# Gate and up projections of a two-layer hybrid encoder as seven quarter products each

## The chip, the cores and the metric

The kernel runs on one core of one Trainium2 chip. The metric is the device time of one execution in microseconds (us). The engines that matter are TensorE (PE, matrix products; its weight loads are listed apart as PEld), VectorE (DVE), ScalarE (ACT) and GpSimd (POOL). SyncE (SP) issues the weight transfers.

## The reference

528 tokens (16 learned meta tokens and 512 inputs) of width 1024 go through two layers. Everything is float32. A layer is attention and a pooling mixer, then a gated MLP; this case is about the MLP.

```
for l in range(DEPTH):                       # 2 layers
    xn = rms_norm(h, attn_norm_g[l])
    ... attention, pooling mixer ...
    h = h + concat([attn, pool]) @ w_out[l]              # 1024 x 1024

    xn = rms_norm(h, ffn_norm_g[l])
    g = causal_dwconv(xn @ w_gate[l], conv_w[l], conv_b[l])   # 1024 x 2816, 3 taps over tokens
    h = h + (gelu(g) * (xn @ w_up[l])) @ w_down[l]            # 1024 x 2816, 2816 x 1024
return h[:, 16:]
```

## The kernel before

Activations lie transposed: the 128 partitions are features, and the 528 tokens run along the free axis, so `h` is 8 tiles of 128 x 528. To keep float32 accuracy every operand is split into a rounded part and the rest: `x = x_hi + x_lo`, `w = w_hi + w_lo`. A product is three matmuls: w_hi x_hi, w_hi x_lo, w_lo x_hi. The RMS factor `rinv` of a token is applied to the result, the gain to `x`.

Weights arrive in units of 1024 rows x 256 columns (2048 elements in each partition). A unit goes through these steps: SP loads `raw[s]` (two slots, s = unit mod 2) once the split of the unit two before it has finished; ACT writes `w_hi[s]` (`split_hi`, L337) once PE has finished with the unit two before; DVE writes `w_lo[s]` (`split_lo`, L348); PE waits for that.

`dense` (L443) is the matmul helper: for each of 8 row tiles k, three products, each as two matmuls of 264 tokens (two halves, two PSUM banks). In the second layer the up and down projections compute only the 512 real tokens, as one matmul of 512. So one output tile of 128 features is 48 matmuls of 264, or 24 of 512.

The MLP loop takes 11 pairs per layer. A pair is one gate unit and one up unit, or four output tiles `gate0, gate1, up0, up1` in PSUM slots 2, 3, 0, 1. Per pair, DVE scales the gate tiles out of PSUM (`scaled`, L1078), splits two units, runs two convolution taps per tile (L1274, L1277), scales the up tiles (L1078, or L1284 in the second layer), and makes `m_lo` (L1292). ACT makes the last tap (L984), gelu (L989) and `m_hi` (L993), and reloads its function table twice. POOL multiplies gelu by up (L764). `m_hi` and `m_lo` keep all 22 tiles. The down projection then takes 4 groups of two output tiles, each over three weight units of 8, 8 and 6 row tiles, and adds once per output tile to `h` (L1248, L1245).

Before the MLP come 8 `out` tiles; after each pair of them DVE adds to `h`, ACT writes `x_hi` (L778) and squares, DVE writes `x_lo` (L1033) and sums squares (L1046). The first gate tile follows at once, waiting for each `x_lo[k]`; a column mean (L453) then gives `rinv` (L817, L818).

Each engine runs its own instruction stream in program order; all order between engines is by semaphores. All order is written out by hand.

Of the kernel before, what the change touches and what calls it, by code (L numbers as in the profile page):

```python
# [31 lines left out]
P = 128  # L32
# [5 lines left out]
UC = 2 * P  # L38
# [10 lines left out]
U_DOWN = U_FFN + 2 * FI  # L49
DOWN_K = [(0, 8), (8, 16), (16, FT)]  # L50
UNITS = U_DOWN + len(DOWN_K) * (D_MODEL // UC)

# [11 lines left out]
class Psum:  # L64
# [7 lines left out]
    def __init__(self):  # L72
# [8 lines left out]
        order += [("gate0", 2), ("gate1", 3), ("up0", 0), ("up1", 1)] * FI  # L81
        order += [(f"down{t}", (2 + t) % 4) for t in range(KT)]
# [18 lines left out]
def build_trunk(nc, x, meta_tokens, attn_norm_g, w_in, q_norm_g, k_norm_g, sinks, w_pool, pool_scale,  # L101
# [5 lines left out]
    with ExitStack() as ctx:  # L107
# [29 lines left out]
        with ExitStack() as sc:  # L137


            q_rot = sb(sc, "q_rot", [P, N_KV_HEADS, NB, 2 * CHUNK])  # L140
# [10 lines left out]
            mix_hi = sb(sc, "mix_hi", [P, KT, L], f32r)  # L151
            mix_lo = sb(sc, "mix_lo", [P, KT, L], f32r)
# [19 lines left out]
        with ExitStack() as sc:  # L172
            m_hi = sb(sc, "m_hi", [P, FT, L], f32r)
            m_lo = sb(sc, "m_lo", [P, FT, L], f32r)
            gate = [sb(sc, f"gate{c}", [P, 2 + L]) for c in range(2)]
            conv = [sb(sc, f"conv{c}", [P, L]) for c in range(2)]
            up = [sb(sc, f"up{c}", [P, L]) for c in range(2)]
            cpar = sb(sc, "cpar", [P, 4, 2])
# [24 lines left out]
        down_used = sem("down_used")  # L203
# [32 lines left out]
        dve_par, dve_rot, dve_attn, dve_ffn = sem("dve_par"), sem("dve_rot"), sem("dve_attn"), sem("dve_ffn")  # L236
        pool_run, pool_rot, act_log = sem("pool_run"), sem("pool_rot"), sem("act_log")
# [68 lines left out]
        def last_user_done(l, unit, i=0):


            old = unit - 2
            if old < 0:  # L310
                if old + UNITS == UNITS - 1:
                    name = f"down{KT - 1}"
                    return filled[ps.slot(name)], ps.before_last_layer(name, l) + 1
                return down_used, l * KT + 1
            if old >= U_DOWN:
                j, n = divmod(old - U_DOWN, 3)
                if n < 2:
# [8 lines left out]
            return filled[ps.slot(name)], ps.before(name, l, i) + 1  # L326


        def split_hi(act, l, unit, i=0, half=None):
# [11 lines left out]
        def split_lo(dve, l, unit, i=0, half=None):  # L341
# [3 lines left out]
            s, t, nk = unit % 2, slot_turn(l, unit, i), unit_rows(unit)  # L345
# [20 lines left out]
        def _(sp):  # L366
# [9 lines left out]
            def load(l, unit, src, i=0):  # L376

                s, n = unit % 2, unit_rows(unit)
                parts = [(raw[s][:, a:a + n // 2], src[:, a:a + n // 2]) for a in (n // 2, 0)]
                sp.wait_ge(lo_split[s], slot_turn(l, unit, i) + 1)  # L380
                for dst, part in parts:
                    sp.dma_start(dst, part).then_inc(raw_loaded[s], 16)

            for l in range(DEPTH):
# [10 lines left out]
                sp.wait_ge(lo_split[s], slot_turn(l, U_POOL) + 1)  # L395
# [5 lines left out]
                for j in range(D_MODEL // UC):  # L401
                    load(l, U_OUT + j, wo[:, :, j * UC:(j + 1) * UC])
                with sp.Fori(0, FI) as i:
                    load(l, U_FFN, wg[:, :, bass.ds(i * UC, UC)], i)
                    load(l, U_FFN + 1, wu[:, :, bass.ds(i * UC, UC)], i)
                for j in range(D_MODEL // UC):
                    for n, (a, b) in enumerate(DOWN_K):
                        load(l, U_DOWN + 3 * j + n, wd[:, a:b, j * UC:(j + 1) * UC])
# [11 lines left out]
        def _(pe):  # L420
# [37 lines left out]
            pe.sem_inc(down_used, 1)  # L458
# [25 lines left out]
            for l in range(DEPTH):  # L484
# [19 lines left out]
                project("k", U_KV, ready=lambda k: pe.wait_ge(xlo_ready, l * (2 * KT) + (k + 1)))  # L504
# [136 lines left out]
                with pe.Fori(0, 2) as i:  # L641
                    for t in range(4):
                        s, unit = open_slot(f"out{t}", l, i), U_OUT + t // 2
                        if t % 2 == 0:
                            pe.wait_ge(lo_split[unit % 2], slot_turn(l, unit, i) + 2)
                        dense(s, unit % 2, (t % 2) * P, rows, mix_hi, mix_lo, ready=mixed if t == 0 else None)\
                          .then_inc(filled[s], 1)


                def mlp_tiles(i, ready=None):  # L650
                    for n, name in enumerate(("gate0", "gate1", "up0", "up1")):
                        s, unit = open_slot(name, l, i), U_FFN + n // 2
                        if n % 2 == 0:
                            pe.wait_ge(lo_split[unit % 2], slot_turn(l, unit, i) + 2)
                        dense(s, unit % 2, (n % 2) * P, eight, x_hi, x_lo, ready=ready if n == 0 else None,
                              real=n >= 2 and l + 1 == DEPTH).then_inc(filled[s], 1)
                        if n == 0 and ready is not None:
                            column_mean("ffn_norm", l, all_mean, sumsq, sq_added,
                                        l * (2 * (KT - 1)) + 2 * (KT - 1))

                mlp_tiles(0, ready=lambda k: pe.wait_ge(xlo_ready, l * (2 * KT) + (KT + k + 1)))
                with pe.Fori(1, FI) as i:
                    mlp_tiles(i)
                with pe.Fori(0, 2) as i:
                    for j in range(2):
                        for n, (a, b) in enumerate(DOWN_K):
                            unit = U_DOWN + 3 * j + n
                            for c in range(2):
                                name = f"down{2 * j + c}"
                                s = open_slot(name, l, i) if n == 0 else ps.slot(name)  # L670
# [98 lines left out]
        def _(act):  # L769
# [33 lines left out]
            for k in range(KT):  # L803
                square(0, 0, k)
# [554 lines left out]
```

## Time and profile before

| what | value |
|---|---|
| median of 3 runs | 1100.65 us (1100.14 to 1100.99) |
| the profiled execution's own time | 1100.07 us |
| its span, first to last instruction | 1098.3 us |
| PE busy | 1064.2 us, 97% |
| PE weight loads | 1001.0 us, 91% |
| DVE busy | 522.4 us, 48% |
| ACT busy | 471.3 us, 43% |
| POOL busy | 123.3 us, 11% |
| matmuls | 7668 |
| granted TensorE clock, mean | 0.988 of 2.4 GHz |

Busy time is the time in which at least one instruction of the engine runs. A matmul's own duration overlaps with its neighbours', so the pace of PE is read from the distance between starts, or from a stretch divided by its matmuls.

### The profile page before, as it was taken

How to read it: one execution, taken by the hardware profiler on the slowest of the kernel's cores; microseconds unless marked ns; L12 is line 12 of the kernel's file. 1: busy time of each engine (PE TensorE's matmuls, PEld its weight loads, DVE VectorE, ACT ScalarE, POOL GpSimd, SP SyncE). 2: the span in 40 equal slices, each digit the busy share in tenths (PEclk: the TensorE clock that was granted, in tenths of full speed). 3: DMA queues.
4: the chain of work that ended last, by engine and by line, in shares of the span. 5: the costliest groups of instructions: out<-in, count | busy, mean ns of one | idle time of the engine just before them, and what ended most of it. 6: DMA issues, size and time to landing. Idle time of an engine off the chain costs nothing.

```text
span 1098.3 us, 18457 instructions
## 1 busy us (share of the span) xinstructions
PE 1064.2 (97%) x7668; PEld 1001.0 (91%) x7668; DVE 522.4 (48%) x690; ACT 471.3 (43%) x662; POOL 123.3 (11%) x121
## 2 busy tenths in 40 slices
PE   6998899999999999999999989999999999999997
PEld 6897799999999999999999978999988999888886
DVE  5667645545445545232336576455455544532221
ACT  5775435444444444122237664364344543421110
POOL 1262000111000111000003510000001100000000
PEclk9989999999999999999999899999999999999999
DMA  6311222322322322323321112223223232233212
GB/s 201 103 49 40 77 77 77 103 89 77 114 76 76 105 86 70 103 78 105 104 78 49 39 40 97 96 77 108 84 76 114 77 111 80 76 106 106 72 61 77
DMA packets 93518, 94.30 MB, mean 86 GB/s; under 512 B 3392, under 2 KB 91800, under 8 KB 93480
## 3 DMA queue, kind: packets, MB, share of 16 engines
q1 hardware_dynamic: 92768, 93.01, 26.4%
q0 software_dynamic: 400, 0.58, 0.2%
q8 instruction: 27, 0.44, 0.2%
q10 hardware_dynamic: 312, 0.18, 0.1%
q14 instruction: 11, 0.09, 0.0%
HBM read 91.65 MB, written 2.10 MB: 85 GB/s over the span
## 4 chain that ended last, share of the span: by engine, by line
PE 82%; ACT 8%; DVE 7%; issue 1%; DMA 1%; SPq 0%; POOL 0%; DVEq 0%; ACTq 0%; POOLq 0%
PE slot L443 80%; ACT probs L919 3%; ACT w_hi L337 1%; DVE nmax L1170 1%; DMA x_in<-in_x 1%; ACT rot_s L844 1%; DVE ms_work L1121 1%; DVE probs L1189 1%; DVE w_lo L348 1%; DVE mix_lo L1205 0%; ACT x_hi L778 0%; DVE den L1181 0%; DVE sumsq L1046 0%; DVE sink_arg L1175 0%; ACT pool_hi L852 0%
## 5 line engine op out<-in xcount | busy, mean ns | idle before, releaser
L443 PE MATMUL slot<-x_hi,w_hi 128*128 128x264 f32 (+1 forms) x1552 | 364.1, 302 | 5.4 <-DVE x_lo L1033 2.7
L443 PE MATMUL slot<-x_lo,w_hi 128*128 128x264 f32 (+1 forms) x1552 | 361.0, 300 | 0.0
L443 PE MATMUL slot<-x_hi,w_lo 128*128 128x264 f32 (+1 forms) x1552 | 360.2, 299 | 0.0
L348 DVE TENSOR_TENSOR w_lo<-raw,w_hi 128x2048 fp32r<-128x2048 f32 (+2 forms) x87 | 194.6, 2237 | 247.6 <-ACT w_hi L337 247.6
L337 ACT ACTIVATE w_hi<-raw 128x2048 fp32r<-128x2048 f32 (+3 forms) x89 | 160.8, 1806 | 260.8 <-PE slot L443 259.5
L443 PEld LDWEIGHTS slot<-x_hi,w_hi 128*128 128x128 f32 x1552 | 254.4, 190 | 17.4 <-DVE u_sb L1152 3.9
L443 PEld LDWEIGHTS slot<-x_lo,w_hi 128*128 128x128 f32 x1552 | 253.0, 190 | 7.3
L443 PEld LDWEIGHTS slot<-x_hi,w_lo 128*128 128x128 f32 x1552 | 252.6, 191 | 7.4
L443 PE MATMUL slot<-m_hi,w_lo 128*128 128x264 f32 (+1 forms) x528 | 140.7, 321 | 0.0
L443 PE MATMUL slot<-m_hi,w_hi 128*128 128x264 f32 (+1 forms) x528 | 140.4, 320 | 0.0
L443 PE MATMUL slot<-m_lo,w_hi 128*128 128x264 f32 (+1 forms) x528 | 140.3, 320 | 0.0
L764 POOL TENSOR_TENSOR up<-up,conv 128x528 f32<-128x528 f32 (+1 forms) x44 | 57.6, 1310 | 577.1 <-ACT conv L989 542.3
L984 ACT ACTIVATE conv<-gate,cpar 128x528 f32<-128x528 f32 (+1 forms) x44 | 36.2, 823 | 151.4 <-DVE gate L1078 151.4
L443 PEld LDWEIGHTS slot<-m_lo,w_hi 128*128 128x128 f32 x528 | 87.6, 188 | 7.9
L443 PEld LDWEIGHTS slot<-m_hi,w_lo 128*128 128x128 f32 x528 | 87.4, 188 | 7.6
L443 PEld LDWEIGHTS slot<-m_hi,w_hi 128*128 128x128 f32 x528 | 87.6, 188 | 7.4
L1078 DVE TENSOR_TENSOR gate<-slot,rinv 128x528 f32<-128x528 f32 x44 | 31.1, 708 | 113.6 <-PE slot L443 113.3
L989 ACT ACTIVATE conv<-conv 128x528 f32<-128x528 f32 (+1 forms) x44 | 28.1, 640 | 73.7 <-DVE conv L1277 73.7
L443 PE MATMUL slot<-mix_hi,w_lo 128*128 128x264 f32 x256 | 52.1, 285 | 0.0
L443 PE MATMUL slot<-mix_hi,w_hi 128*128 128x264 f32 x256 | 52.1, 285 | 0.0
L443 PE MATMUL slot<-mix_lo,w_hi 128*128 128x264 f32 x256 | 51.9, 284 | 0.0
L1248 DVE TENSOR_TENSOR h<-slot,h 128x528 f32<-128x528 f32 x24 | 16.9, 706 | 54.5 <-PE slot L443 54.0
(142 smaller groups left out, 931.3 us busy)
## 6 DMA issues: line engine op xcount, KB each, us to landing
raw<-in_w_gate SPq DMA_DIRECT2D x44, 512.0 KB, 4.6
raw<-in_w_up SPq DMA_DIRECT2D x44, 512.0 KB, 4.4
raw<-in_w_down SPq DMA_DIRECT2D x32, 512.0 KB, 4.3
raw<-in_w_in SPq DMA_DIRECT2D x19, 512.0 KB, 4.9
raw<-in_w_out SPq DMA_DIRECT2D x16, 512.0 KB, 4.5
raw<-in_w_down SPq DMA_DIRECT2D x16, 384.0 KB, 3.6
x_in<-in_x SPq DMA_DIRECT2D x4, 512.0 KB, 7.7
out<-y_out SPq DMA_DIRECT2D x8, 256.0 KB, 3.0
```

The lines of the kernel that those rows point to most:

```text
L337: ins = nc.scalar.activation(w_hi[s][:, a:b], raw[s][:, a:b], ACT.Copy)
L348: ins = nc.vector.tensor_tensor(w_lo[s][:, a:b], raw[s][:, a:b], w_hi[s][:, a:b].bitcast(f32), ALU.subtract)
L443: ins = nc.tensor.matmul(out_part, w[ws][:, r, cols], a[:, k, tokens], start=first and n == 0 and w is w_hi and a is a_hi, stop=end and w ...
L764: nc.gpsimd.tensor_tensor(up[c][:, t0:], up[c][:, t0:], conv[c][:, t0:], ALU.mult)\
L844: ins = nc.scalar.activation(rot_s[to:to + 32], sine[fr:fr + 32], ACT.Copy)
L919: ins = nc.scalar.activation(probs[:, y, t, 0:nk], slot[s][:, t // 2, col], ACT.Exp, bias=nm[:, y, t:t + 1], scale=q_scale[:, b, t // 2, t ...
L984: nc.scalar.activation(conv[c][:, t0:], gate[c][:, 2 + t0:], ACT.Identity, bias=cpar[:, 3, c:c + 1], scale=cpar[:, 2, c:c + 1]).then_inc(t ...
L989: nc.scalar.activation(conv[c][:, t0:], conv[c][:, t0:], ACT.Gelu).then_inc(gelu_ready, 1)
L1078: nc.vector.tensor_tensor(tok(dst), halves(s), tok(rinv[:]), ALU.mult).then_inc(evac[s], 1)
L1121: rot.link(nc.vector.reciprocal(ms_work[:], ms_work[:]))
L1170: ch.link(nc.vector.tensor_reduce(nmax[:, y].rearrange("p (a t) -> p a t", a=2), view, op=ALU.max, axis=AX.X, negate=True))
L1248: nc.vector.tensor_tensor(tok(h[:, k]), halves(s), tok(h[:, k]), ALU.add).then_inc(evac[s], 1)
```

## The change

The gate and up units are computed by a seven-product scheme. The 1024 x 256 weight unit is seen as 2 x 2 blocks: rows 0 to 511 and 512 to 1023 (h), columns 0 to 127 and 128 to 255 (c). The activations are seen as 2 x 2 blocks too: features 0 to 511 and 512 to 1023, tokens in two halves of 264 (`width`; 258 in the second layer, for tokens 12 to 527, gate and up alike). Seven products P1 to P7 of 128 x 512 by 512 x width replace the eight. Each is 4 row tiles x 3 matmuls = 12 matmuls, so a unit has 84 matmuls of 264 or 258.

- Operands of the weights, in elements per partition of a unit: plain blocks are split into high and low part (operand 1: 1024, operand 4: 512). Four sums or differences of blocks, which POOL writes to `w_sum` with four `tensor_tensor` instructions of 512 elements (`operand_sums`), are split too (operands 2 and 3: 1024 each). That is 3584 elements where a unit had 2048. ACT makes the high parts (`operand_hi`), DVE the low parts (`operand_lo`).
- Operands of the activations: built once per layer behind the `out` tiles (`t_sums`, `t_low` on DVE, `t_hi` on ACT).
- Accumulation: P6 and then P7 go on adding in the bank of P1, P3 in the bank of P5. ACT copies the bank to SBUF after P1, P5, P6 and P4 (`save`, four per unit, 264 elements); DVE adds each of four output blocks from one saved copy and one bank (`add_block`, four per unit). PE waits for a save before it goes on in that bank.
- The gate tile is scaled by `rinv` in SBUF (`scale_gate`). The up tile is not scaled; the down result is, so each down tile takes two DVE instructions (`add_down`).
- The middle activations are kept for a third of the pairs (4, 4 and 3). After each third comes its part of the down projection (8, 8 and 6 row tiles, all 8 output tiles), added to `h` each time: 24 tiles per layer are added instead of 8.
- The `out` tiles are taken in the order 0, 4, 1, 5, 2, 6, 3, 7, and their weights loaded as 128-column pieces.
- The last tap is an ACT Copy with a scale, its bias moved into gelu. All loops of the out, MLP and down stages are written out.

```diff
-                with pe.Fori(1, FI) as i:
-                    mlp_tiles(i)
...
+CHUNKS = [(0, 4), (4, 8), (8, FI)]
+PRODUCTS = {"P1": ("ext", 0, "ext", 0, 1), "P2": ("ext", 1, "ext", 1, 1), "P3": ("base", 2, "ext", 2, 3),
+            "P4": ("ext", 2, "base", 3, 4), "P5": ("base", 0, "base", 0, 2), "P6": ("base", 1, "base", 1, 2),
+            "P7": ("base", 3, "base", 2, 3)}
+ORDER = ("P1", "P5", "P2", "P6", "P3", "P4", "P7")
+FIRST_ORDER = ("P1", "P5", "P2", "P4", "P6", "P3", "P7")
...
+                def product(name, unit, kks, first, last):
+                    f, s = ffn_turn(l, unit), unit % 2
+                    wk, wn, tk, tn, ready = PRODUCTS[name]
+                    pe.wait_ge(opnd_lo, 4 * f + ready)
+                    if first and name in ("P6", "P3", "P7"):
+                        pe.wait_ge(prod_saved, 4 * f + save_order(f).index({"P6": "P1", "P3": "P5", "P7": "P6"}[name]) + 1)
...
+                    for kk in kks:
+                        for n, (w, t) in enumerate(((0, 0), (0, 1), (1, 0))):
+                            ins = nc.tensor.matmul(dst, w_op[w][:, wn, kk], t_op[t][:, tn, kk, 0:width], ...)
...
+                            else:
+                                pe.wait_ge(block_added, 4 * (f - 1))
+                            if unit > U_FFN:
+                                for name in ORDER:
+                                    product(name, unit, range(4), True, True)
+                                continue
+                            pe.wait_ge(tlo_ready, 3 * (4 * l + 3))
+                            for name in FIRST_ORDER[0:4]:
+                                product(name, unit, range(3), True, False)
+                            pe.wait_ge(tlo_ready, 3 * (4 * l + 4))
...
+                def operand_sums(unit):
...
+                    if f > 0:
+                        pool.wait_ge(opnd_lo, 4 * (f - 1) + 2)
+                    nc.gpsimd.tensor_tensor(w_sum[:, 0], a21, a22, ALU.add).then_inc(sum_ready, 1)
+                    pool.wait_ge(sum_ready, 4 * f + 1)
+                    nc.gpsimd.tensor_tensor(w_sum[:, 1], w_sum[:, 0], a11, ALU.subtract).then_inc(sum_ready, 1)
+                    pool.wait_ge(sum_ready, 4 * f + 2)
+                    if f > 0:
+                        pool.wait_ge(opnd_lo, 4 * (f - 1) + 3)
+                    nc.gpsimd.tensor_tensor(w_sum[:, 2], a12, w_sum[:, 1], ALU.subtract).then_inc(sum_ready, 1)
+                    nc.gpsimd.tensor_tensor(w_sum[:, 3], a21, a11, ALU.subtract).then_inc(sum_ready, 1)
```

The order within one unit on ACT: `operand_hi` 1 of the next unit, save of the first product; in an up unit the last tap of tile 0; `operand_hi` 2, second save; in an up unit the tap of tile 1; `operand_hi` 3 and 4, third and fourth save; then, in a gate unit, `mixed_hi` (m_hi) of the pair before, and in an up unit gelu. On DVE: `add_block` 2 and 3 of the unit before; in an up unit `scale_gate` of tile 1; `operand_lo` 1; in an up unit `earlier_taps` of tile 0; `operand_lo` 2, `add_block` 0, `operand_lo` 3; in an up unit the taps of tile 1; `operand_lo` 4, `add_block` 1; in a gate unit `scale_gate` of tile 0 and `mixed_lo` (m_lo) of the pair before. A save waits for its product and for the blocks of the unit two before; `operand_hi` 1 and 4 wait for the weights in `raw` and for P2 or P4 of the unit two before, `operand_hi` 2 and 3 for `sum_ready` and P6 or P7 of that unit. SP loads a gate or up unit once all four `operand_lo` of the unit two before are done. `tap2` waits for `scale_gate`. Between two thirds, DVE does the four `operand_lo` of the next gate unit under the last down unit, and POOL the sums of the next units as soon as their weights have arrived.

## Rows read from the trace of the kernel before

**Rows 1.** The page: busy us, share of the span and instructions of each engine.

```profile
PE 1064.2 (97%) x7668; PEld 1001.0 (91%) x7668; DVE 522.4 (48%) x690; ACT 471.3 (43%) x662; POOL 123.3 (11%) x121
```

**Rows 2.** The chain that ended last: start us, us, engine, line, instructions.

```profile
125.75 54.09 PE slot L443 x438
...
180.73 392.46 PE slot L443 x3216
...
720.60 367.37 PE slot L443 x2064
```

**Rows 3.** One pair: us, then PE, PEld, DVE, ACT, POOL, clock, DMA, GB/s.

```profile
233.40:256.80 23.40, 23.40 (x193) 23.40 (x192) 11.57 (x13) 10.30 (x10) 2.66 (x2) 1.00 0.29 90
```

**Rows 4.** DVE timeline, gate0 in two pairs: start us, us, what [idle before].

```profile
304.13 0.71 DVE L1078 TENSOR_TENSOR gate<-slot,rinv 128x528 f32<-128x528 f32 x1 [5.17 <-PE slot L443]
...
327.62 0.71 DVE L1078 TENSOR_TENSOR gate<-slot,rinv 128x528 f32<-128x528 f32 x1 [5.17 <-PE slot L443]
```

**Rows 5.** DVE timeline in the second layer, gate0 in two pairs.

```profile
789.18 0.71 DVE L1078 TENSOR_TENSOR gate<-slot,rinv 128x528 f32<-128x528 f32 x1 [0.32 <-PE slot L443]
...
812.01 0.71 DVE L1078 TENSOR_TENSOR gate<-slot,rinv 128x528 f32<-128x528 f32 x1 [0.32 <-PE slot L443]
```

**Rows 6.** Timeline of PE, matmuls into one bank (a side projection).

```profile
81.41 0.28 PE L443 MATMUL slot<-x_lo,w_hi 128*128 128x264 f32 x1
...
81.89 0.28 PE L443 MATMUL slot<-x_hi,w_lo 128*128 128x264 f32 x1
```

**Rows 7.** DVE groups by form: count, busy us, mean ns, idle before.

```profile
L348 DVE TENSOR_TENSOR w_lo<-raw,w_hi 128x2048 fp32r<-128x2048 f32 x77 | 179.2, 2327 | 186.5 <-ACT w_hi L337 186.5
...
L1277 DVE SCALAR_TENSOR_TENSOR conv<-gate,cpar,conv 128x528 f32<-128x528 f32 x22 | 16.9, 769 | 0.8
...
L1292 DVE TENSOR_TENSOR m_lo<-up,m_hi 128x528 f32 x22 | 14.5, 696 | 0.0
...
L1152 DVE TENSOR_TENSOR u_sb<-slot,rinv 128x264 f32<-128x264 f32 x12 | 5.1, 428 | 0.4 <-PE slot L443 0.4
...
L1052 DVE TENSOR_TENSOR w_lo<-raw,w_hi 128x1024 fp32r<-128x1024 f32 x1 | 1.2, 1220 | 0.0
```

**Rows 8.** ACT groups by form.

```profile
L989 ACT ACT_TABLE_LOAD x22 | 28.2, 1283 | 0.4
...
L940 ACT ACTIVATE mix_hi<-slot 128x256 fp32r<-128x256 f32 x16 | 6.2, 387 | 4.9 <-PE slot L595 4.9
...
L337 ACT ACTIVATE w_hi<-raw 128x1024 fp32r<-128x1024 f32 x4 | 4.3, 1072 | 0.0
```

**Rows 9.** POOL groups by form.

```profile
L764 POOL TENSOR_TENSOR up<-up,conv 128x528 f32<-128x528 f32 x22 | 29.2, 1326 | 292.5 <-ACT conv L989 272.2 <-DVE up L1078 20.3
...
L734 POOL TENSOR_TENSOR q_rot<-rot_c,rot_s 128x512 f32<-128x512 f32 x8 | 11.7, 1460 | 0.0
...
L747 POOL TENSOR_TENSOR run_a<-u_sb 128x528 f32<-128x528 f32 x4 | 4.3, 1066 | 39.1 <-DVE u_sb L1152 39.1
```

**Rows 10.** Timeline of DVE where POOL also works.

```profile
56.85 3.42 DVE L348 TENSOR_TENSOR w_lo<-raw,w_hi 128x2048 fp32r<-128x2048 f32 x1
...
75.07 0.92 DVE L1175 TENSOR_TENSOR sink_arg<-nm,sink_all 128x4 f32<-128x4 f32 x1
76.15 0.43 DVE L1152 TENSOR_TENSOR u_sb<-slot,rinv 128x264 f32<-128x264 f32 x1 [0.16 <-PE slot L443]
```

**Rows 11.** Timeline of POOL in the same stretches.

```profile
56.27 1.84 POOL L729 TENSOR_TENSOR rot_c<-head,sq 128x528 f32<-128x528 f32 x1 [4.49 <-DVE k_dup L1131]
...
74.90 1.07 POOL L747 TENSOR_TENSOR run_b<-run_a 128x528 f32<-128x528 f32 x1
76.05 1.30 POOL L747 TENSOR_TENSOR run_a<-run_b 128x528 f32<-128x528 f32 x1
```

**Rows 12.** Timeline of ACT between the out tiles and the MLP loop.

```profile
180.77 0.70 ACT L817 ACTIVATE ms_work<-slot,eps 128x528 f32<-128x528 f32 x1 [1.64 <-PE slot L453]
...
182.78 0.65 ACT L818 ACTIVATE rinv<-ms_work 128x528 f32<-128x528 f32 x1
```

More of the change, by code:

```diff
@@ L80, in __init__ @@
         order += [(f"out{t}", (2 + t) % 4) for t in range(KT)] + [("ffn_norm", 0)]
-        order += [("gate0", 2), ("gate1", 3), ("up0", 0), ("up1", 1)] * FI
-        order += [(f"down{t}", (2 + t) % 4) for t in range(KT)]
+        order += [(f"down{c}_{t}", (2 + t) % 4) for c in range(len(CHUNKS)) for t in range(KT)]
         for name, slot in order:
@@ L650, in mlp_tiles @@
[L650 to L659, printed above, removed]
@@ L995, in _ @@
[L995 to L1003 removed]
+                width, (na, nb) = half_tokens(l)
@@ new lines, in _, with save @@
+                for kk in range(4):
+                    if kk < 2:
+                        split_hi(act, l, U_OUT + 2 + kk)
+                    if kk == 3:
+                        for n in range(1, 5):
+                            operand_hi(act, l, U_FFN, n)
+                    t_hi(kk)
+                t0 = N_META if l + 1 == DEPTH else 0
+                def save(f, n):
+                    s = f % 2
+                    if f >= 2:
+                        act.wait_ge(block_added, 4 * (f - 1))
+                    if f % FT == 0:
+                        act.wait_ge(*norm_added(l, 1, KT - 1))
+                    if f % FT == 1:
+                        act.wait_ge(evac[ps.slot("ffn_norm")], ps.before("ffn_norm", l) + 1)
+                    name = save_order(f)[n]
+                    act.wait_ge(prod_done, product_count(f, name))
+                    pair, half, n = {"P1": (0, 0, 0), "P5": (1, 0, 1), "P6": (0, 0, 2), "P4": (1, 1, 3)}[name]
+                    bank = slot[(2 if s == 0 else 0) + pair][:, half, 0:width]
+                    nc.scalar.activation(saved[s][n][:, 0:width], bank, ACT.Copy).then_inc(prod_saved, 1)
@@ new lines, in add_block @@
+                def add_block(f, kind, i, n):
+                    s, (c, half) = f % 2, divmod(n, 2)
+                    if n == 0 and i > 0:
+                        if kind == "gate":
+                            dve.wait_ge(conv_ready, l * FT + 2 * i)
+                        else:
+                            dve.wait_ge(mlo_ready, l * FT + 2 * i)
+                    dve.wait_ge(prod_done, product_count(f, ("P2", "P3", "P7", "P7")[n]))
+                    banks = [slot[2 if s == 0 else 0], slot[3 if s == 0 else 1]]
+                    u3, p2, p53 = [banks[m // 2][:, m % 2, 0:width] for m in range(3)]
+                    dve.wait_ge(prod_saved, 4 * f + save_order(f).index(("P1", "P6", "P4", "P6")[n]) + 1)
+                    in0, in1 = [(saved[s][m][:, 0:width], bank) for m, bank in ((0, p2), (2, p53), (3, u3), (1, u3))][n]
+                    cols = (na, nb)[half]
+                    if kind == "gate":
+                        dst = gate[c][:, 2 + cols.start:2 + cols.stop]
+                    else:
+                        dst = up[c][:, cols]
+                    nc.vector.tensor_tensor(dst, in0, in1, ALU.add).then_inc(block_added, 1)
```

612 lines of the change are left out of this document (434 added, 178 removed).

## The prediction, made before the changed kernel was run

> **What bounds the kernel now.** I read the page first: PE is busy in 97% of the span, no other engine in half of it [rows 1]. Then the chain of waits: in each layer one unbroken PE stretch covers nearly the whole MLP and part of what follows [rows 2]. The first, 392.46 us for 3216 matmuls of 264, is 122.0 ns each. These are 2064 of gate and up (2112 less the first tile's 48), 1056 of down and 96 of the next layer. The windows of a single pair show no gap in PE and the granted clock at 1.00, the upper level of 2.4 GHz, while DVE works 11.6 us, ACT 10.3 and POOL 2.7 of 23.4 [rows 3]. So the loop's time is the number of matmuls by their pace, and half of DVE's and ACT's time and most of POOL's is free. The reader should see that every matmul removed pays in full, as long as the operands come in time.
>
> The pace per pair, from gate0 to the next gate0: 327.62 - 304.13 = 23.49 us in layer one (192 matmuls of 264, 122.3 ns) [rows 4]; 812.01 - 789.18 = 22.83 in layer two (96 of 264 and 48 of 512) [rows 5]. That gives (22.83 - 96 x 0.1223) / 48 = 231 ns for 512 columns, so 0.438 ns a column, and 119.7 ns for the new width of 258.
>
> **Matmuls saved.** A pair becomes 2 x 84 = 168 matmuls: 168 x 122.3 = 20.55 us in layer one, 168 x 119.7 = 20.11 in layer two. Saved: 11 x (23.49 - 20.55) + 11 x (22.83 - 20.11) = 32.3 + 29.9 = 62.2 us. Two doubts about the pace. Twelve matmuls in a row now accumulate in one bank, where they alternated; the side projections of before do that too, four starts apart by 81.89 - 81.41 = 0.48 us, 120 ns each [rows 6]: no cost. And PE has a few waits every 12 matmuls, in code without loops. I charge 1 us for all of it; bounds 0 and, as a rival below, one matmul slot per product. Down stays at 1056 matmuls and 528 of 512.
>
> **Work added on the other engines, per pair.** DVE, with starts some 0.07 us closer than the durations: low operands 2 x (3 x 1.15 + 0.6 for the one of half the size) = 8.1; eight `add_block` of 264 at 0.40 = 3.2; two `scale_gate` 1.3 (as `m_lo`, two SBUF inputs); four taps 3.0; two `m_lo` 1.3. Sum 16.9, of a PE pair of 20.55 [rows 7]. ACT: high operands 2 x (3 x 1.07 + about 0.6, the same pace for 512) = 7.6; eight saves at 0.39 = 3.1; taps, gelu and `m_hi` 4.0; the table reloads, two of 1.28 per pair, go, as Copy replaces Identity, if Copy needs none, as the splits between them suggest; sum 14.7, and 17.3 if they stay [rows 8]. POOL: two multiplications at 1.33, some 2.6, and eight sums of 512. Nothing shows such a sum; the lower bound is the flat addition of 528 (1.066, so 1.03 for 512), the upper the one of 512 in blocks of 64 (1.46, disturbed ones included) [rows 9]. I take 1.1, nearer the flat one, since a sum's blocks are 128 long: 8.8, together 11.4. Each engine alone fits.
>
> **They do not fit side by side.** This is the point that decides. DVE's `w_lo` of 2048 started at 56.85 while POOL's multiplication ran until 58.11, and took 3.42 us, where the average is 2.33 [rows 7]: it stood still, then worked 60.27 - 58.11 = 2.16. A DVE instruction on four elements took 0.92 for the same reason, from 75.07 until POOL's addition ended at 75.97 [rows 10, 11]. Two engines that both read SBUF this way take turns by whole instructions. DVE's 13.7 us of such work per pair (all but `add_block`) and POOL's 11.4 make 25.1 us, more than PE's 20.55 and more than today's 23.49. Before, the same sum was 8 and 2.7.
>
> `add_block` has one input in PSUM. The row of such an instruction (76.15, 0.43 us as ever) under a POOL addition shows DVE undisturbed, but that addition took 1.30 instead of 1.07 [rows 10, 11]. The Trainium skill, SBUF — State Buffer, section Who interferes with whom, says that a DVE instruction with at most one SBUF input stays out of the shared pair; by that rule the sum stays at 25.1. By the 0.24 us that the row shows, eight of them would add up to 1.9: 27.0. DVE's row agrees with the rule, POOL's does not quite; I keep 25.1 as one bound.
>
> The other bound: a blocked instruction has its start-up behind it when its turn comes (2.16 against 2.33), so 0.10 to 0.13 saved, at up to 18 changes of turn per pair: 25.1 - 1.8 to 2.3 = 23. I take 23.3 us as what a pair wants when both engines always have work: 1.4 us per unit above PE's 10.3.
>
> **What the order absorbs.** Operands are made one unit ahead, so DVE may lag. The tightest path I find is in an up unit: DVE's last two blocks and `scale_gate` (about 2 us), ACT's tap, two high operands and save of P6 (2.8), due when P7 starts, 6 x 12 x 0.1223 = 8.8 us into the unit. So a lag up to 4 us is free. The ends of each third relieve: the first unit's operands are made beneath the down products, and the last two units need no sums (4.4 us each). In a third of 8 units the lag grows over five: 5 x 1.4 = 6.9, so PE loses 6.9 - 4 = 2.9. In one of 6 units it grows over three, 4.2: nothing. Bounds: at 25.1 per pair and no lag free, 11 and 7; at 22 a pair, 0.
>
> **The entry.** Before, the first gate tile follows out7 with no gap on PE. Now DVE must, after out7: add it (0.70), three fused instructions of 264 (0.4 each), wait for ACT's high part of 1056 elements (1.07), and write its low part (1.15), with semaphores some 4.5; before that, it is 1 to 2 late, since t_sums, the first unit's low operands and POOL's sums meet there. PE has 4 x 9 matmuls, 4.4 us, to cover it. So 1 to 4 us lost, I take 2.5 a layer. Then `rinv` comes later: ACT's two roots take 182.78 + 0.65 - 180.77 = 2.66 with a table reload [rows 12], now behind the four saves of the first unit. So DVE scales the first gate tile about 2 us into the second unit: the first third starts with a lag of 2 and loses 4.9 rather than 2.9.
>
> **Hidden otherwise.** Down after a third: PE has 72 matmuls of the older tiles (8.8 us; 5.9 in the short third) against some 4 for POOL's product, `m_hi` and `m_lo` of the last tile: nothing; the reserve is 1.9 us in the short one, so exposed it would cost at most that. `add_down`: two instructions, 1.35 us, twice per down unit of 11.7 (short 8.8), beside 2.2 of split: nothing, except at the very end, where the second addition stands before the output: 0.7. The narrower loads of out weights have a unit's time of 11.7 us and none of today's loads shows as a wait of PE in the loop (DMA share 0.29 [rows 3]): 0, and some 2 us if one were late.
>
> **Sum.** Per layer 2.5 + 4.9 + 2.9 = 10.3, two layers 20.6; end 0.7; waits 1: 22.3. The profiled execution took 1100.07 us (span 1098.3 and 1.8 around it), 0.6 below the median. 1100.1 - 62.2 + 22.3 = 1060.2; on the scale of the median 1061.
>
> **Rivals.** Changes beyond 0.2% (2.2 us) can be told from none.
>
> 1. The turns cost nothing: sums fall into DVE's waits for products, the lag never passes 4 us. For it: today POOL's 2.7 us a pair cost the loop nothing, and DVE has 3.6 us of waits left. Against: DVE will be without waits in up units (9.3 us of 10.3 before any POOL). Leaves entry 2.5 x 2, end and waits 1.7: 1044.6, so 1045.
>
> 2. Slower: DVE and POOL set the pace of the loop, with no free lag, at the 25.1 us of rows' whole durations. All pairs but the last of each third: 16 x 25.1 + 3 x 20.55 + 3 x 20.11 = 523.6 against 11 x 23.49 + 11 x 22.83 = 509.5: +14.1, with entry, end and waits 6.7: 1121. It decides from (509.5 - 6.7 - 122.0) / 16 = 23.8 us per such pair. For it: all 18 blocking instructions stand in program order before something PE needs. Against: the unit's lead and the saved start-ups.
>
> 3. The new structure on PE costs a matmul slot per product: 308 x 0.12 = 37 more: 1098 with the rest, 1095 where the lag then grows less. For it: three waits before a product, code fetched without loops. Against: the stretch of the out tiles and the first gate tile, with a wait for every k in part of it, runs 438 matmuls in 54.09 us, 123.5 ns each [rows 2].
>
> 4. That it saves nothing in PE columns is excluded by 84 calls per unit.
>
> **Chances.** Forecast 0.50 (its own range 1051 to 1080); rival 1, 0.25; rival 2, 0.13; rival 3, 0.10; anything else 0.02. Rivals 1 and 3 are faster too: faster 0.84, same 0.03, slower 0.13. The range must take in rival 1 and the way towards rival 2: 1043 to 1098.
>
> **What will show it.** The count of matmuls stays 7668, since layer one goes from 2112 to 1848 in gate and up and layer two from 1056 + 528 to 1848; the forms tell: 1848 of 264 and 1848 of 258. Starts 120 to 122 ns apart inside a product (rival 3: a gap at each twelfth). `operand_lo` of 1024 with a mean over 1.3, and POOL's sums over 1.2, show turns taken (rival 1: 1.2 and 1.07). PE's gaps sit before P7 and P1 in the fourth to sixth unit of a third, released by ACT's save or DVE's low operand; rival 2 has them in every unit from the second. A gap of 1 to 4 us lies before row tile 3 of the first products. Granted clock stays 1.00 within the loop. Wrong would be a time over 1098 with `operand_lo` undisturbed, or PE gaps at the ends of thirds.

## The result: slower by 1.3%, and the profile after

| what | before | after |
|---|---|---|
| median, runs | 1100.39 us (1099.56 to 1100.99, 4) | 1113.88 us (1112.45 to 1119.23, 4) |
| ratio to before, 95% interval | | 1.0129, 1.0112 to 1.0145 |
| profiled execution, span | 1100.07, 1098.3 | 1112.45, 1110.7 |

The forecast was 1061 us, and 0.13 for slower. 12.4 us were lost between the profiled executions, where 62.2 had been saved in matmuls: 74.6 us went somewhere.

The page of the changed kernel, busy time and four lines of the 40 slices:

```profile
PE 1023.4 (92%) x7668; PEld 977.9 (88%) x7668; DVE 880.6 (79%) x1060; ACT 545.4 (49%) x936; POOL 439.0 (40%) x297
...
PE   6999898988999889998999979998899988999897
...
DVE  5667689999579995699766676999975999659964
...
POOL 1262014664246643463004411256605666056600
PEclk8989999999999999999999899999999989999999
```

Against [rows 1], PE has lost 41 us of busy time and 5 points of its share. DVE went from 522 to 881 us, POOL from 123 to 439. In the slices of the two MLPs DVE stands at 9 wherever PE falls to 8.

The groups of DVE, by form:

```profile
L433 DVE TENSOR_TENSOR w_lo<-w_sum,w_hi 128x1024 fp32r<-128x1024 f32 x88 | 145.8, 1662 | 1.8 <-ACT w_hi L426 1.8
...
L433 DVE TENSOR_TENSOR w_ext_lo<-raw,w_ext_hi 128x512 fp32r<-128x512 f32 x44 | 71.4, 1623 | 0.0
...
L1609 DVE TENSOR_TENSOR m_lo<-work,m_hi 128x528 fp32r<-128x528 f32 x22 | 27.1, 1259 | 3.4 <-ACT m_hi L1194 2.9
...
L1589 DVE TENSOR_TENSOR gate<-sq,slot 128x264 f32<-128x264 f32 x44 | 17.6, 419 | 0.9 <-PE slot L761 0.9
```

A low operand of 1024 took 1.22 us before [rows 7]. It now takes 1.66 on average, the one of 512 takes 1.62 instead of 0.68 (its mean in experiment 1), and `m_lo` 1.26 instead of 0.70. `add_block`, with one input in PSUM, takes the 0.42 of [rows 7]; its 176 instances lie between 0.407 and 0.431, whatever POOL does. POOL's first sum, min, median and max of 44 (ns):

```profile
L897 POOL TENSOR_TENSOR w_sum<-raw x44: 1277/1294/2325, 147.7 to 1041.2; 128x512 f32<-128x512 f32 x44
```

So an undisturbed sum takes 1.28 us. The forecast had 1.1.

What this does to PE is seen where the second third of layer one loses its time. DVE, POOL, ACT and PE in the same stretch (start us, us, what, idle before):

```profile
363.35 2.26 DVE L433 TENSOR_TENSOR w_lo<-w_sum,w_hi 128x1024 fp32r<-128x1024 f32 x1
365.53 1.79 DVE L1601 SCALAR_TENSOR_TENSOR work<-gate,par_all,work 128x528 f32<-128x528 f32 x1
367.36 1.67 DVE L1603 SCALAR_TENSOR_TENSOR work<-gate,par_all,work 128x528 f32<-128x528 f32 x1
368.96 1.75 DVE L433 TENSOR_TENSOR w_ext_lo<-raw,w_ext_hi 128x512 fp32r<-128x512 f32 x1
370.63 0.76 DVE L1589 TENSOR_TENSOR work<-ms_work,slot 128x264 f32<-128x264 f32 x2
```

```profile
364.61 2.16 POOL L899 TENSOR_TENSOR w_sum<-w_sum,raw 128x512 f32<-128x512 f32 x1
366.84 1.63 POOL L903 TENSOR_TENSOR w_sum<-raw,w_sum 128x512 f32<-128x512 f32 x1
368.43 1.73 POOL L904 TENSOR_TENSOR w_sum<-raw 128x512 f32<-128x512 f32 x1
```

```profile
369.07 0.73 ACT L1186 ACTIVATE work<-work,par_all 128x528 f32<-128x528 f32 x1 [6.31 <-DVE work L1603]
369.71 1.04 ACT L426 ACTIVATE w_ext_hi<-raw 128x1024 fp32r<-128x1024 f32 x1
370.66 0.37 ACT L1173 ACTIVATE sq<-slot 128x264 f32<-128x264 f32 x1
```

```profile
362.00 0.36 PE L761 MATMUL slot<-x_hi,w_hi 128*128 128x264 f32 x1 [1.52 <-ACT ms_work L1173]
...
371.17 0.56 PE L761 MATMUL slot<-x_hi,w_hi 128*128 128x264 f32 x1 [3.13 <-ACT sq L1173]
...
372.18 0.43 PE L761 MATMUL slot<-x_lo,w_hi 128*128 128x264 f32 x1
372.40 0.42 PE L761 MATMUL slot<-x_hi,w_lo 128*128 128x264 f32 x1
```

POOL's sum of 364.61 ends at 366.77, the tap that DVE started at 365.53 ends 0.55 later, at 367.32; the next sum then ends at 368.47 and the next tap at 369.03. Four instructions in turns: the taps take 1.79 and 1.67 us instead of 0.77, the sums 2.16 and 1.63 instead of 1.28. ACT sat idle for 6.31 us before the gelu that needs that second tap. Behind gelu in ACT's program stand a high operand and the save of P1; PE, done with P1, P5 and P2 of the fifth unit of this third, waits for that save until 371.17, 3.13 us, before it starts P6. The gap of 1.52 us at 362.00 is of the other kind: P7 of the fourth unit waits for the save of P6. And the matmuls behind the gap start 0.22 us apart, where the loop has 0.12. The windows there (us, PE, PEld, DVE, ACT, POOL, granted clock, DMA share, GB/s):

```profile
362.00:368.00 6.00, 6.00 (x48) 5.82 (x48) 5.96 (x5) 0.76 (x2) 4.61 (x3) 1.00 0.01 3
...
366.00:372.00 6.00, 2.87 (x21) 2.69 (x21) 5.96 (x7) 2.93 (x5) 4.89 (x4) 0.89 0.07 4
372.00:378.00 6.00, 6.00 (x43) 6.00 (x43) 6.00 (x5) 2.94 (x7) 4.50 (x3) 0.83 0.52 171
378.00:384.00 6.00, 6.00 (x52) 6.00 (x51) 5.97 (x5) 3.92 (x7) 5.47 (x4) 1.00 0.58 177
```

The clock's mean fell to 0.89 and 0.83: for part of the stretch PE ran at the lower of its two levels, 1.2 GHz. That is behind the gap of 3.13 us; behind the one of 1.52 it stayed at 1.00, and from 378 it was 1.00 again.

PE's waits in the two MLPs, and the whole second third as one window:

```profile
PE slot L761 <- ACT sq L1173: 31.1, 10, 3.1
...
PE slot L761 <- ACT ms_work L1173: 13.5, 9, 2.2
...
PE slot L761 <- DVE x_lo L1548: 6.1, 2, 3.4
...
PE slot L761 <- ACT rinv L982: 3.3, 2, 1.7
```

```profile
321.20:415.21 94.01, 85.20 (x674) 84.48 (x674) 91.33 (x92) 49.28 (x82) 52.64 (x31) 0.96 0.26 80
```

The third took 94.01 us, where 672 matmuls at 121.2 ns are 81.4. PE stood 8.8 us; the other 3.8 are matmuls at the lower clock. Over the six thirds, by the same windows, PE stands for 14.2 + 8.8 + 4.6 us in layer one and 13.8 + 7.8 + 4.7 in layer two, 53.9 together. Some 21 of the 74.6 are left. The clock accounts for nearly all of it. In the six us behind nine of the ten waits of 3.1 us for the save of P1, and behind the two of 3.4 and 2.7 us for `x_lo`, its mean is 0.52 to 0.76, in nine of these eleven windows 0.72, which costs (1.00 - 0.72) x 6 = 1.7 us; behind the eleven shorter waits (0.8 to 2.2 us) and the save at 511.90 it is 1.00. All together that is an estimate of 20 us. The stages outside the MLP differ by less: the one between the layers took 0.9 us more, the end 0.3 more, the start 0.8 less.

### The profile page after: what moved, and what is told of

Read it like the earlier page. It is cut to its first block, busy times and chain, and to the rows that moved or that the text cites. A ratio compares the mean times of both kernels' runs of the same rounds, so it can differ in the third digit from the quotient of the medians.

```text
span 1110.7 us, 19117 instructions
## 1 busy us (share of the span) xinstructions
PE 1023.4 (92%) x7668; PEld 977.9 (88%) x7668; DVE 880.6 (79%) x1060; ACT 545.4 (49%) x936; POOL 439.0 (40%) x297
## 4 chain that ended last, share of the span: by engine, by line
PE 57%; DVE 25%; ACT 9%; issue 7%; DMA 1%; SPq 0%; ACTq 0%; DVEq 0%
PE slot L541 33%; PE slot L761 22%; DVE w_lo L433 6%; DVE w_ext_lo L433 3%; ACT probs L1083 3%; DVE m_lo L1609 2%; DVE work L1601 2%; DVE work L1603 1%; DVE work L1589 1%; DVE gate L1589 1%; DVE nmax L1411 1%; DMA x_in<-in_x 1%; ACT w_ext_hi L426 1%; PE slot L596 1%; ACT w_hi L426 1%
## 5 line engine op out<-in xcount | busy, mean ns | idle before, releaser
L761 PE MATMUL slot<-x_hi,w_hi 128*128 128x264 f32 (+1 forms) x528 | 154.7, 293 | 44.6 <-ACT sq L1173 31.1
L761 PE MATMUL slot<-x_hi,w_lo 128*128 128x264 f32 (+1 forms) x528 | 153.3, 290 | 0.0
L761 PE MATMUL slot<-x_lo,w_hi 128*128 128x264 f32 (+1 forms) x528 | 153.2, 290 | 0.0
L433 DVE TENSOR_TENSOR w_lo<-w_sum,w_hi 128x1024 fp32r<-128x1024 f32 x88 | 145.8, 1662 | 1.8 <-ACT w_hi L426 1.8
L761 PEld LDWEIGHTS slot<-x_hi,w_hi 128*128 128x128 f32 x528 | 102.8, 195 | 48.1 <-DVE w_ext_lo L433 32.9
L433 DVE TENSOR_TENSOR w_ext_lo<-raw,w_ext_hi 128x1024 fp32r<-128x1024 f32 x88 | 137.1, 1558 | 0.0
L396 DVE TENSOR_TENSOR w_lo<-raw,w_hi 128x2048 fp32r<-128x2048 f32 (+2 forms) x43 | 97.0, 2255 | 24.2 <-ACT w_hi L385 23.8
L761 PE MATMUL slot<-t_ext_hi,w_ext_hi 128*128 128x264 f32 (+1 forms) x352 | 100.8, 286 | 9.4 <-DVE x_lo L1548 6.1
L761 PEld LDWEIGHTS slot<-x_lo,w_hi 128*128 128x128 f32 x528 | 103.3, 196 | 0.1
L761 PEld LDWEIGHTS slot<-x_hi,w_lo 128*128 128x128 f32 x528 | 103.3, 196 | 0.0
L761 PE MATMUL slot<-t_ext_hi,w_ext_lo 128*128 128x264 f32 (+1 forms) x352 | 100.3, 285 | 0.0
```

The source lines that it names most:

```text
L396: ins = nc.vector.tensor_tensor(w_lo[s][:, a:b], raw[s][:, a:b], w_hi[s][:, a:b].bitcast(f32), ALU.subtract)
L433: nc.vector.tensor_tensor(dst, src, hi.bitcast(f32), ALU.subtract).then_inc(opnd_lo, 1)
L761: ins = nc.tensor.matmul(dst, w_op[w][:, wn, kk], t_op[t][:, tn, kk, 0:width], start=first and kk == kks[0] and n == 0 and name in ("P1", ...
```

## The experiments

Times are medians; the kernel before ran beside each set at 1100.4 to 1102.0 us.

**1. No sums on POOL.** Operands 2 and 3 are split from plain blocks, so the output isn't the reference's.

```diff
-                    (base[:, 0:8], sums[:, 0:8]), (base[:, 8:16], sums[:, 8:16])
+                    (base[:, 0:8], rows[:, :, 1]), (base[:, 8:16], rows[:, :, 1])
...
-                        operand_sums(unit + 2)
```

> Leaves out the four weight sums of each unit on POOL; the operands that held them are split from plain blocks of the same size instead, so ACT, DVE and PE do as much as in the changed kernel. Theory A (DVE and POOL take turns at SBUF by whole instructions, and their 26.3 us of such work per pair is what sets the pace): low operands of 1024 fall from a mean of 1.66 to about 1.22 us, the gaps of PE in the thirds vanish but for the entry, 1045 to 1052 us. Theory B (PE loses by its own new structure: waits at every product, straight-line code): stays above 1090. Theory C (DVE's added work alone, 16.9 us a pair in program order, is too late): stays above 1085.

Measured 1048.72 us, ratio 0.951 (0.947 to 0.954). Low operands 2 and 3, and a stretch of 61.3 us within a third:

```profile
L432 DVE TENSOR_TENSOR w_lo<-raw,w_hi 128x1024 fp32r<-128x1024 f32 x88 | 106.5, 1216 | 1.8 <-ACT w_hi L425 1.8
```

```profile
300.00:361.30 61.30, 61.30 (x508) 61.30 (x507) 47.31 (x66) 32.37 (x54) 5.24 (x4) 1.00 0.32 104
```

With DVE at 77% PE has no gap. So the saving is real (1100.4 - 62.2 = 1038.2; of the 10 us above it, PE's waits at the two entries, 0.4 and 2.1 us a layer, are 5), and in the loop neither the new structure on PE nor DVE's added work alone costs anything. 65 of the 74.6 us hang on POOL's sums.

**2. POOL as busy, without reads.** Each sum is a fill of 1408 elements; operands as in 1.

```diff
-                    nc.gpsimd.tensor_tensor(w_sum[:, 0], a21, a22, ALU.add).then_inc(sum_ready, 1)
...
+                    nc.gpsimd.memset(fill, 0.0).then_inc(sum_ready, 1)
...
```

> As the run without sums, but POOL issues in the place of each sum a fill of 1408 elements that reads nothing, with the same waits and signals, meant to last about 1.25 us. So POOL is as busy and ACT waits for it as before, but it reads no SBUF. Theory A: DVE's instructions keep their undisturbed length and the time is that of the run without sums within 4 us. Theory D (POOL is simply late, and ACT and DVE wait for its signals): 1100 us or more, with ACT's high operands idle before them.

Measured 1048.12 us, ratio 0.951 (0.949 to 0.953). The fills (four such rows):

```profile
L900 POOL MEMSET w_sum<- 128x1408 f32 x44 | 56.2, 1277 | 365.5 <-DVE w_lo L433 212.2 <-DMA raw<-in_w_gate 145.0 <-issue 8.2
```

The same 1.28 us, the same waits and signals, and the time of the run without sums; DVE's low operand of 512 takes 0.68 us, as there. It isn't POOL's lateness that costs but that it reads SBUF.

**3. The sums on DVE.** Full computation. The order of the four becomes 1, 4, 2, 3, and ACT's second high operand waits for three of them. The comments in the cut are added here.

```diff
-                        operand_sums(unit + 2)          # POOL
...
+                            if not is_plain(unit + 2):  # DVE, at the end of a unit
+                                dve_sums(unit + 2)      # the same four additions, nc.vector
```

> The four sums of a unit are made by DVE, at the end of the unit two before; POOL keeps only the product of gelu and up. Full computation. A DVE sum of 512 should take 0.65 where POOL's takes 1.28 and stops DVE meanwhile. Theory A: DVE 16.9 + 5.2 = 22.1 us per pair against PE's 20.55, POOL 2.65 in turns: lag grows by 0.8 to 2 us a unit over five units of a long third, most of it absorbed: 1058 to 1075 us. Theory C (DVE's own work in program order is the bound): slower than the changed kernel, over 1114.

Measured 1078.22 us, ratio 0.980 (0.978 to 0.982), 3 over the range. DVE took on 176 instructions and the kernel became 36 us faster. A DVE sum beside POOL's product, one alone, and the marks of a pair (`scale_gate` of tile 1 in two pairs); then that product:

```profile
335.05 1.82 DVE L1562 TENSOR_TENSOR w_sum<-raw 128x512 f32<-128x512 f32 x1
...
345.97 0.68 DVE L1562 TENSOR_TENSOR w_sum<-raw 128x512 f32<-128x512 f32 x1
...
349.93 0.71 DVE L1614 TENSOR_TENSOR gate<-gate,rinv 128x528 f32<-128x528 f32 x1
...
373.68 0.71 DVE L1614 TENSOR_TENSOR gate<-gate,rinv 128x528 f32<-128x528 f32 x1
```

```profile
334.67 1.65 POOL L911 TENSOR_TENSOR work<-work 128x528 f32<-128x528 f32 x1 [64.43 <-DVE work L1607]
```

The first stood until POOL ended at 336.32: 1.82 us instead of 0.68. A pair took DVE 23.75 us (373.68 - 349.93).

**4. Sums and product on DVE.** As 3, and POOL's product of gelu and up becomes DVE's.

```diff
-                        nc.gpsimd.tensor_tensor(up[c][:, t0:], up[c][:, t0:], conv[c][:, t0:], ALU.mult)\
+                        nc.vector.tensor_tensor(up[c][:, t0:], up[c][:, t0:], conv[c][:, t0:], ALU.mult)\
```

> The four sums and the product of gelu and up are both made by DVE; POOL does nothing in the loop. Full computation. With the sums alone on DVE a pair took DVE 23.76 us, of which some 2.2 stood behind POOL's two products; two DVE products cost 1.3. Theory A: 22.9 us a pair, 0.4 us less lag per unit in the inner units: 1064 to 1073 us. If a whole-instruction turn were no cost to DVE and its own work alone counted (theory C), taking more work onto DVE would give 1084 or more.

Measured 1063.65 us, ratio 0.964 (0.961 to 0.968). A pair is 22.73 us by the same marks. DVE then does all the element work of the loop at its undisturbed lengths: that is its own time per pair.

**5. Four parts instead of three, sums on POOL.**

```diff
-CHUNKS = [(0, 4), (4, 8), (8, FI)]
+CHUNKS = [(0, 3), (3, 6), (6, 9), (9, FI)]
```

> Middle activations kept for four parts (3, 3, 3 and 2 pairs) instead of three (4, 4, 3); sums stay on POOL. If the lag grows by some 2.9 us a unit in the inner units of a part and 3 to 4 us are free (theory A with relief at the ends), a part of 3 pairs loses 4.7 us and one of 2 none, where the changed kernel loses 11.8, 11.8 and 4.5 per layer (plus the entry): 14 us less per layer, 1083 to 1092. If DVE and POOL set the pace of every pair alike (no slack), the time stays within 5 us of 1114.

Measured 1101.01 us, ratio 1.0015 (0.9997 to 1.0034): 13 better than the change, not 22 to 31.

```profile
PE slot L761 <- ACT sq L1173: 15.7, 6, 3.1
PE slot L761 <- ACT ms_work L1173: 9.0, 6, 2.2
```

PE's waits for saves fell from 44.6 to 24.7 us in these two rows. The direction is right, the size is not: DVE's busy time rose from 881 to 896 us. Why a part of three pairs loses more than the last third did is not settled.

**6. Four parts, sums and product on DVE.** Experiments 4 and 5 together.

```diff
-CHUNKS = [(0, 4), (4, 8), (8, FI)]
+CHUNKS = [(0, 3), (3, 6), (6, 9), (9, FI)]
...
-                        nc.gpsimd.tensor_tensor(...)    # four sums, one product
+                        nc.vector.tensor_tensor(...)
```

> As the run with sums and product on DVE, and the middle activations kept for four parts (3, 3, 3, 2 pairs). Full computation. Lag grows by (22.9 / 2 - 10.3) = 1.2 us a unit over three inner units of a part, nearly all free; against it each layer has 8 more output tiles to add on DVE (1.35 us each) in a down stage where DVE has room: 1054 to 1064 us. If the lag free of cost is smaller than 3 us, 1065 to 1072.

Measured 1056.91 us, ratio 0.959 (0.955 to 0.962): the best full kernel, 43 us faster than before and 57 than the change. Its chain (start us, us, what) and PE's waits in the MLP:

```profile
279.35 61.08 PE slot L761 x504
340.43 35.01 PE slot L541 x288
```

```profile
PE slot L761 <- ACT rinv L982: 4.4, 2, 2.2
...
PE slot L761 <- ACT sq L1173: 3.2, 7, 0.7
```

Six of the eight parts pass without a gap: 61.08 us for 504 matmuls, 121.2 ns each. The waits left in the MLP lie in the first part of each layer, some 5 us a layer with the 2.2 for `rinv`, and 0.6 us ahead of each layer's last down stage.

**7. Half the sums.** Sums 1 and 2 are left out, and what they fed is split or added from plain blocks, so the output isn't the reference's.

```diff
-                    nc.gpsimd.tensor_tensor(w_sum[:, 0], a21, a22, ALU.add).then_inc(sum_ready, 1)
...
-                    nc.gpsimd.tensor_tensor(w_sum[:, 1], w_sum[:, 0], a11, ALU.subtract).then_inc(sum_ready, 1)
...
-                    nc.gpsimd.tensor_tensor(w_sum[:, 2], a12, w_sum[:, 1], ALU.subtract).then_inc(sum_ready, 1)
+                    nc.gpsimd.tensor_tensor(w_sum[:, 2], a12, a11, ALU.subtract).then_inc(sum_ready, 2)
```

> Leaves out two of the four POOL sums of a unit (operand 2 is split from a plain block, the third sum reads plain blocks). DVE and PE work unchanged. A dose: 4 x 1.28 us less of POOL reads a pair, 26.3 - 5.1 = 21.2 against PE's 20.55. Theory A: the lag stays in what is free, 1047 to 1058 us. A cost in proportion to POOL's work, with no threshold, would give the middle between the changed kernel and the run without sums, 1081.

Measured 1050.39 us, ratio 0.953 (0.950 to 0.956). A pair of inner units took 22.06 us on DVE, above PE's 20.36, and yet the time is within 2 us of the run without sums: nearly all of the lag stayed in what is free.

**8. Six sums.** Two more per unit into a spare tile.

```diff
+                    nc.gpsimd.tensor_tensor(spare[:, 0], a21, a22, ALU.add).then_inc(spare_ready, 1)
...
+                    nc.gpsimd.tensor_tensor(spare[:, 1], a21, a22, ALU.add).then_inc(spare_ready, 1)
```

> Adds two more POOL sums of 512 elements per unit into a spare tile that nobody reads; the rest is the changed kernel. Theory A: DVE and POOL already set the pace of the inner units, so each adds its 1.28 us there: some 14 us per long third, 9 in the short one, 3 at the entry, both layers: 1180 to 1210 us. If POOL's reads only cost where they happen to meet, some half of that, below 1160.

Measured 1165.07 us, ratio 1.057 (1.052 to 1.062), between the two expectations: an inner pair went from 26.28 to 28.82 us, 0.64 per added sum and not 1.28. So DVE isn't held for all of a POOL instruction. How long it is held can be estimated: experiment 4's pair of 22.73 us, less its eight sums (2 x 2.53) and two products (1.24), leaves 16.4 us of DVE's own work. The pairs with 6, 10 and 14 POOL instructions (sums and two products) are 5.6, 9.9 and 12.4 us longer: 0.94, 0.99 and 0.89 us for each POOL instruction of 1.3. Each step of two sums per unit adds 4 x 1.28 = 5.1 us of POOL per pair; the first (experiment 7 to the change) lengthened the pair by 26.28 - 22.06 = 4.22 us, the second by 2.54. Why the second step cost DVE less is not settled.

**9 to 11. Saves ahead of the high operands on ACT**, on the best kernel (9), with five parts (10), and on the change itself (11).

```diff
+                            save(f, 1)
                             if ffn:
                                 operand_hi(act, l, nxt, 2)
-                            save(f, 1)
                             if kind == "up":
                                 tap2(i, 1)
+                            save(f, 2)
                             if ffn:
                                 operand_hi(act, l, nxt, 3)
                                 operand_hi(act, l, nxt, 4)
-                            save(f, 2)
                             save(f, 3)
```

```diff
-CHUNKS = [(0, 3), (3, 6), (6, 9), (9, FI)]              # 10 alone
+CHUNKS = [(0, 3), (3, 5), (5, 7), (7, 9), (9, FI)]
```

> As the run with four parts and sums and product on DVE, and on ACT the second and third save of a unit stand ahead of the high operands 2 and 3, so that PE waits less for ACT when DVE lags. Full computation. The run before it still had 3.2 us of PE waits on saves; with them gone and less lag passed on: 1051 to 1057 us. If PE's remaining loss is the entry (rinv, last row tile) and the clock, no change: 1055 to 1059.

> The same with five parts (3, 2, 2, 2, 2 pairs). 8 more output tiles a layer for DVE to add (1.35 us each), in shorter down stages. If four parts already keep the lag in what is free, 1053 to 1062, no better than four; if not, 3 us better.

> The changed kernel with that order on ACT alone; sums and product stay on POOL. Tests the free lag: the forecast put it at 4 us, limited by the save of P6 behind ACT's high operands. If that path is the tightest one, some 1.5 us more is free in each of six thirds, 9 us: 1102 to 1108. If DVE's low operands (blocked by POOL) set it, no change beyond 2 us.

Measured 1064.08 (ratio 0.9675), 1062.54 (0.966) and 1128.12 us (1.026, 1.024 to 1.029): 7 us worse than 6, no gain from a fifth part, and 14 worse than the change. My reading of the tightest path falls. In 11:

```profile
PE slot L761 <- ACT sq L1173: 42.9, 14, 4.6
```

PE waits longer for the save of P1 (31.1 before). In ACT's program the high operands and, at a part's end, the split of the first down weights now stand behind waits for products; that this is the way the time is lost was not tried by itself. In experiment 9 a part of three pairs and its down stage take PE 97.6 us where experiment 6 takes 96.1; the inner pair on DVE is unchanged at 22.73.

**12. The kernel before, with eight POOL sums per pair.**

```diff
                 with pool.Fori(0, FI) as i:
+                    for n in range(8):
+                        ch.link(nc.gpsimd.tensor_tensor(spare[:], tab[:, :, 0], tab[:, :, 1], ALU.add))
                     for c in range(2):
```

> The kernel before, unchanged, with eight POOL additions of 512 elements (four blocks of 128 from the constants, into a spare tile that nobody reads) ahead of the two products of each pair. The dose of the changed kernel where DVE has less to do. DVE's instructions with two SBUF inputs are some 9 us a pair here (two w_lo, four taps, two m_lo), POOL's reads become 8 x 1.28 + 2.6 = 12.9: 22 of 23.5 us. Theory A (a threshold at PE's time per pair): w_lo takes longer than 2.3 us on average, and the time stays within 4 us of before. A cost per instruction that meets another, hidden by nothing: 8 x 22 sums x 0.3 us or more, 1150 us or above.

Measured 1113.78 us, ratio 1.012 (1.010 to 1.014): 9 us over the range. The chain's two long stretches of PE, then POOL's first eight sums of layer one and a DVE instruction beside them:

```profile
188.03 392.46 PE slot L445 x3216
...
734.31 367.37 PE slot L445 x2064
```

```profile
115.86 11.89 POOL L765 TENSOR_TENSOR spare<-cst 128x512 f32<-128x512 f32 x8
...
117.35 1.18 DVE L1188 TENSOR_TENSOR den<-row_sum,sink_exp 128x4 f32<-128x4 f32 x1
```

The stretches are those of [rows 2] to a hundredth: in the loop the same dose costs nothing. (By [rows 7] DVE's own share there is 2 x 2.33 + 4 x 0.76 + 2 x 0.70 = 9.1 us a pair, as the expectation has it; the prediction's 8 is too low.) They start 7.3 and 13.7 us later. The first eight sums of a layer run at the end of attention, whose chain goes through small DVE instructions: the one shown takes 1.18 us where the kernel before has 0.15. Not all of the 7.3 us is theirs, for at 114 us, ahead of the first sum, this execution already ran 2.1 us behind. So the same sums are free in a loop where DVE has room, and cost time beside a chain of latencies.

## Why the prediction was wrong, by its steps

**Matmuls saved: right.** The six undisturbed parts of experiment 6 run at 121.2 ns in layer one (122.3 assumed) and 120.1 in layer two (119.7 assumed), the stretch of experiment 1 at 121 ns. Single-bank accumulation and the waits per product cost nothing: rival 3 is out.

**The turns: right mechanism, mis-sized.** The step that failed is the term "I take 23.3 us as what a pair wants when both engines always have work". The measured period, from one `scale_gate` to that of the next pair:

```profile
358.63 0.71 DVE L1596 TENSOR_TENSOR gate<-gate,rinv 128x528 f32<-128x528 f32 x1
...
384.91 0.71 DVE L1596 TENSOR_TENSOR gate<-gate,rinv 128x528 f32<-128x528 f32 x1
```

26.28 us, by experiment 8's estimate 16.4 of DVE's own work and 9.9 in which POOL holds it. The forecast was short by two parts: a sum takes 1.28, not 1.1 (8 x 0.18 = 1.4), and of DVE's own 16.9 it counted 13.7, as if `add_block`, 3.2, cost the pair nothing. In the other direction it deducted 1.8 us for start-ups, while the ten POOL instructions, 12.9 us, hold DVE for 3.0 less than they last; whether that is start-ups or POOL at work beside `add_block`, no run separates. So the forecast's upper bound with 1.28 in it, 13.7 + 12.9 = 26.6, meets the measurement by luck: 3.2 left out and 3.0 not deducted cancel. I took the flat addition of [rows 9] as nearest; it adds two views of one tile, and the row of 512 in blocks (1.46), or POOL's product (1.33), was the nearer one. The Trainium skill, GPSIMD Engine Reference, section Elementwise — side-by-side cycle accounting, gives 4497 ns for such an addition of 2048 elements; an estimate by that page is a quarter of it, 1.12 us, for 512, or more with a start that doesn't shrink. The 1.28 measured lies 0.16 above the quarter, which agrees with that, while [rows 9]'s 1.066 lies below it.

The growth per unit was thus 26.28 / 2 - 10.2 = 2.9 us and not 1.4. Five units make 14.7, and the second third lost 12.6 us (94.01 - 81.4) by gaps and clock. Of the 14.7 us 8.8 became gaps, so 5.9 were free where the forecast had 4. My path to it, the save of P6, was only the first of two to give way: P7 waits in the fourth and sixth unit (1.52 and 1.03 us), but the larger gaps, 3.13 us each, lie before P6 of the fifth and seventh and come through gelu and the save of P1. Experiment 11 moved the saves ahead, and PE then waited longer for the save of P1.

With 2.9 a unit in its own sum the forecast would have been 2 x (2.5 + 12.7 + 10.7 + 4.8) + 1.7 = 63.1 us of losses instead of 22.3, so 1101 us for the profiled execution: the pair explains 41 of the 52 us by which the forecast missed it, and the rest is the next step.

**The clock: missing.** The forecast had it at 1.00 throughout the loop and gave it no term. It fell behind nearly every wait of 2.7 to 3.4 us and behind none of the shorter ones, about 3.8 us of slow matmuls in the second third and an estimated 20 in all. A gap of 3.1 us costs some 1.7 us beyond its length.

**The entry: nearly right.** Forecast 2.5 us a layer; the gap ahead of row tile 3 was 3.41 in layer one and 2.70 in layer two (0.4 in experiment 1, without the sums), and another of 1.62 came where the forecast had only a lag:

```profile
179.66 0.59 PE L761 MATMUL slot<-t_ext_hi,w_ext_hi 128*128 128x264 f32 x1 [3.41 <-DVE x_lo L1548]
...
189.73 0.39 PE L761 MATMUL slot<-t_ext_hi,w_ext_hi 128*128 128x264 f32 x1 [1.62 <-ACT rinv L982]
```

**Rival 2** (both engines set the pace with no free lag, 1121 us, 0.13) has the number nearest to the result, but not its mechanism. It used 25.1 per pair; with the 26.28 measured its own sum gives 1140, and 1113.9 was measured, since part of the lag is free. Its breaking point of 23.8 us per pair isn't borne out either: experiment 3, at 23.75, is not level with the kernel before but 22 us faster, although without POOL's sums at the ends. The chance of 0.13 for slower was too low: the forecast's pair was 3 us short and its clock had no term.

**Rival 1** (turns free) is what the kernel would be without them: forecast 1045, measured 1048.7.

## What to carry to other kernels

When work is moved to an idle engine, ask what it shares with the busy ones, not how idle it is. On DVE and POOL add up the times of instructions with two SBUF inputs and of POOL's that read SBUF: if the sum passes the bound of the loop, look for a lag that grows from unit to unit; the busy share of either engine doesn't show it, and the same work is cheaper on DVE alone, even on a DVE at 80%. A missing price that decides between a gain and a loss deserves the pessimistic row.

## What the runs showed that I had not expected

- POOL also held a DVE copy of 8 elements with a single SBUF input: 162 ns in the kernel before, 1.15 us on average of 22 in experiment 12. Two of its DVE rows:

```profile
303.87 3.51 DVE L1299 TENSOR_TENSOR m_lo<-up,m_hi 128x528 f32 x2
307.31 1.25 DVE L1275 COPY cpar<-par_all 128x8 f32 x1
```

- The sentence of the Trainium skill that the prediction leans on (SBUF — State Buffer, section Who interferes with whom) holds for DVE instructions with at most one SBUF input outside the 2-port modes; the prediction leaves that condition out. Whether this copy runs in such a mode no run here shows.
- POOL's fills, which read nothing, stop DVE no more than an idle POOL does (1048.1 against 1048.7 us).
- Two sums per unit cost 2 us, four cost 65, six 116: next to nothing while the lag stays in what is free, then 63 and 51 us for each further two.
